# w_down in eleven pieces, wider spacing of four output tiles, an earlier FFN gate

## What was changed

The w_down load is cut into eleven pieces of two pairs' rows (0.52 MB as stored on chip), issued behind pairs 8 to 18, each waiting only for what lay in its own place. The output tiles 12 to 15 move from hook steps 4, 6, 8, 10 (two steps are a pair) to 4, 7, 10, 13, and the transposes of the last h2 quarter from steps 13 to 16 to steps 16 to 19. The rows and weights of the FFN gate lie in the product buffer's slots 10 to 21 instead of in w_down's place, are loaded behind pair 2 instead of pair 8, and its four pieces are computed behind pairs 4 to 7 instead of 9 to 12. The state load `STF` moves from pair 8 to pair 10. Of the first gate's four pieces, two move from mixer item 6 to item 7.

```diff
--- before.py
+++ after.py
@@ -458,8 +458,15 @@
     assert cur[0] <= x_end
     cur[0] = x_end
     WDN = alloc([128, NPAIR, D], BF16)
-    ROWB2 = WDN[:, 18:20, :].rearrange("p a n -> p (a n)").bitcast(F32)
-    ROWG2 = WDN[:, 20:22, :].rearrange("p a n -> p (a n)").bitcast(F32)
+    gt_flat = GT_.rearrange("p a n -> p (a n)")
+
+    def in_gt(i, n):
+        ap = gt_flat[:, i * G2COLS:i * G2COLS + n]
+        lo = place[id(GT_)][0] + 2 * i * G2COLS
+        return ap, lo, lo + 2 * n
+    ROW2, row2_lo, row2_hi = in_gt(10, 4 * D)
+    ROWB2, ROWG2 = ROW2[:, 0:2 * D].bitcast(F32), ROW2[:, 2 * D:4 * D].bitcast(F32)
+    PG2, pg2_lo, pg2_hi = in_gt(14, 4 * KC * 256)
     STF = alloc([128, NCH, 32], F32)
     STFP = alloc([128, NCH, 2], F32)
     print("SBUF bytes/partition: phase1 %d, phase2 %d of %d" % (p1_end, cur[0], ARENA_BYTES))
@@ -1057,8 +1064,8 @@
             PW_item((n - 1) // 4, (n - 1) % 4)
         if n == 9:
             PWS_item()
-        if n == 6:
-            for p in range(4):
+        if n in (6, 7):
+            for p in (2 * (n - 6), 2 * (n - 6) + 1):
                 gate1[p]()
                 if p < 2:
                     ada_load(2, p + 2)
@@ -1110,6 +1117,8 @@
     def g_alias(i):
         lo = place[id(GT_)][0] + i * 2 * G2COLS
         regs = overlap(lo, lo + 2 * G2COLS, p1x)
+        if i >= 10:
+            regs = regs + [r_rows2] + r_pg2
         r_g[i].alias(regs)
         r_gs[i // 2].alias(regs)
     for rr in r_usb + r_tsb:
@@ -1118,15 +1127,15 @@
     r_corr = R("corr")
     r_stf = R("stf")
     r_stfp = [R("stfp%d" % ch) for ch in range(NCH)]
-    r_wdnq = [R("wdn%d" % q) for q in range(4)]
-    s_wdnq = [new_sem("wdnq%d" % q) for q in range(4)]
-    def p1y():
-        for rr in r_wdnq + [r_stf, r_rows2] + r_stfp + r_pada[0:4]:
-            rr.alias(r_wout + [r for c in range(4) for r in r_by[c]] + r_bys + [r_gt1] + r_xn2)
+    r_wdn = [R("wdn%d" % q) for q in range(NPAIR // 2)]
+    r_pg2 = [R("pg2_%d" % p) for p in range(4)]
+    p1y = ([(WOUT, r_wout), (BY[0], r_by[0] + r_by[3]), (BY[1], r_by[1]), (BYS, r_bys), (GT1P, [r_gt1]), (GT1S, [r_gt1])] +
+           [(ap, [rr]) for ap, rr in zip(XN2, r_xn2)])
 
     def load_wdn(q):
-        i0, i1 = q * 6, min(NPAIR, (q + 1) * 6)
-        dma1("pool", flat(WDN[:, i0:i1, :]), wdn_d[:, i0 * D:i1 * D], writes=[r_wdnq[q]], sem=s_wdnq[q])
+        lo = place[id(WDN)][0] + q * 4 * D
+        r_wdn[q].alias(overlap(lo, lo + 4 * D, p1y))
+        dma1("pool", flat(WDN[:, 2 * q:2 * q + 2, :]), wdn_d[:, 2 * q * D:(2 * q + 2) * D], writes=[r_wdn[q]])
 
     def fw_of(kk, c):
         return VECS[:, V_FW + kk * NCH + c:V_FW + kk * NCH + c + 1]
@@ -1285,29 +1294,32 @@
             h2_all(2)
             samp_tr_ev(6, XNS, r_xns, G2T, S2T, [r_g2, r_s2], H2B, 1024, r_h2s)
             state_out()
-        if k in (4, 6, 8, 10):
-            t = 10 + k // 2
+        if k in (4, 7, 10, 13):
+            t = 12 + (k - 4) // 3
             o_tile(t, next_pair())
             b2(t)
-        if k in (13, 14, 15, 16):
-            h2_T(3, k - 13, 6 + k % 2, "act")
+        if k in (16, 17, 18, 19):
+            h2_T(3, k - 16, 6 + k % 2, "act")
         i = k // 2
         if k % 2 == 0:
             return
-        if i == 8:
-            p1y()
+        if i == 2:
+            r_rows2.alias(overlap(row2_lo, row2_hi, p1x))
             K.dma("sp", lambda e: [e.dma_start(out=ROWB2, in_=rows_d[2:3, :].to_broadcast([128, D])),
                                    e.dma_start(out=ROWG2, in_=rows_d[3:4, :].to_broadcast([128, D]))], next_misc(), 2, writes=[r_rows2])
+            for p in range(4):
+                ap = PG2[:, p * KC * 256:(p + 1) * KC * 256]
+                r_pg2[p].alias(overlap(pg2_lo, pg2_hi, p1x))
+                dma1("pool", ap.rearrange("p (a n) -> p a n", a=2), ada_src(5, p), writes=[r_pg2[p]])
+                ada[(5, p)] = (ap.rearrange("p (k n) -> p k n", n=256), r_pg2[p])
+        if 4 <= i < 8:
+            gate2[i - 4]()
+        if i == 10:
+            for rr in [r_stf] + r_stfp:
+                rr.alias([r for ap, regs in p1y for r in regs])
             dma1("sp", flat(STF), stf_d, writes=[r_stf])
-            for p in range(4):
-                dma1("pool", PADA[p].rearrange("p (a k) n -> p a (k n)", k=4), ada_src(5, p), writes=[r_pada[p]])
-                ada[(5, p)] = (PADA[p], r_pada[p])
-        if 9 <= i < 13:
-            gate2[i - 9]()
-        if i in (13, 14, 16, 18):
-            q = (13, 14, 16, 18).index(i)
-            r_wdnq[q].alias([r_rows2] + r_pada)
-            load_wdn(q)
+        if 8 <= i < 19:
+            load_wdn(i - 8)
 
     tok = {}
 
@@ -1322,7 +1334,7 @@
             for hb in range(2):
                 K.op("pe", mm_part(PS[0:rows, b + hb, :], [GT_[:, i, g0:g0 + rows] for i in range(i0, i1)],
                                    [WDN[:, i, hb * 512:(hb + 1) * 512] for i in range(i0, i1)], n == 0, n == 2),
-                     reads=rg + (r_wdnq[0:2] if n == 0 else r_wdnq[2:4]), writes=[r_ps[b + hb]])
+                     reads=rg + r_wdn[i0 // 2:(i1 + 1) // 2], writes=[r_ps[b + hb]])
         tok[t] = (b, load_x(t, y_d, reads=[r_yd[t]]))
 
     def down_b(t):
```

## The computation

```python
mod = (jax.nn.silu(c) @ w_ada + b_ada)[:, None, :]            # (B, 1, 6*D)
sh1, sc1, gt1, sh2, sc2, gt2 = jnp.split(mod, 6, axis=-1)
h = rmsnorm(x, g_pre_mix) * (1 + sc1) + sh1
proj = h @ w_in                                                # v_pool | x_conv | B | C
...
mix = jnp.concatenate([y_pool, y_conv], axis=-1) @ w_out
x = x + gt1 * rmsnorm(mix, g_post_mix)
h2 = rmsnorm(x, g_pre_ffn) * (1 + sc2) + sh2
up = h2 @ ffn_w_up                                             # (B, T, 2*D_FF), D = 1024, D_FF = 2816
ffn_in = jnp.concatenate([ffn_buf, up], axis=1)
a, b = jnp.split(causal_dwconv(ffn_in, ffn_conv_w), 2, axis=-1)
f = (jax.nn.silu(a) * b) @ ffn_w_down
x = x + gt2 * rmsnorm(f, g_post_ffn)
```

## Where the time went without the edit

| | |
|---|---|
| time, median of 3 runs | 776.26 us (775.28 to 776.65) |
| the profiled execution's own time | 774.03 us |
| its span (slowest core, core 6) | 772.5 us |
| span of the other cores | 764.2 to 772.4 us |
| TensorE matmul busy | 697.8 us, 90% |
| VectorE busy | 502.4 us, 65% |
| ScalarE busy | 346.7 us, 45% |
| GpSimd busy | 210.0 us, 27% |
| chain that ended last | TensorE 73%, DMA 14%, VectorE 4% |

### One profiled run, no edit

The page is one execution under the profiler, slowest core; times in us unless marked ns, Lnnn a source line. Parts: engine busy times, 40 slices in busy tenths (PEclk is TensorE's granted clock), DMA queues, the critical chain, the costliest instruction groups (busy, mean ns, idle before and its releaser), DMA issues.

```text
span 772.5 us, 12026 instructions; the slowest of 8 cores (764.2 to 772.5 us)
## 1 busy us (share of the span) xinstructions
PE 697.8 (90%) x4020; PEld 339.9 (44%) x4096; DVE 502.4 (65%) x660; ACT 346.7 (45%) x617; POOL 210.0 (27%) x252
## 2 busy tenths in 40 slices
PE   0269879998998999899998999999999999999995
PEld 0234445454544444345443444444444444444442
DVE  1247847788887898878975722228888888833222
ACT  2236725464647878673443421125455454521111
POOL 4202100001100222253443410005667667540000
PEclk9979989999999999999999999999999999999999
DMA  8999995288834876569499923334543444013211
GB/s 157 209 196 248 191 201 75 81 194 163 191 109 141 167 194 144 133 155 174 72 158 168 173 71 109 109 110 109 81 74 67 71 73 77 1 41 137 109 68 41
DMA packets 29293, 97.37 MB, mean 126 GB/s; under 512 B 4160, under 2 KB 4672, under 8 KB 28592
## 3 DMA queue, kind: packets, MB, share of 16 engines
q0 software_dynamic: 16272, 54.96, 42.1%
q1 hardware_dynamic: 12960, 41.65, 16.0%
HBM read 125.51 MB, written 18.92 MB: 187 GB/s over the span
## 4 chain that ended last, share of the span: by engine, by line
PE 73%; DMA 14%; DVE 4%; issue 4%; ACT 3%; POOL 1%; DVEq 0%; ACTq 0%; POOLq 0%
PE ps L796 44%; PE ps L298 21%; PE ps L289 5%; DMA arena<-w_ada 5%; DMA arena<-w_in_p 5%; DMA arena<-w_up 3%; PE ps L763 2%; PE ps L306 1%; ACT arena L714 1%; POOL arena L536 1%; ACT arena L555 1%; DVE arena L952 1%; DVE arena L1187 0%; DVE arena L988 0%; DVE arena L841 0%
## 5 line engine op out<-in xcount | busy, mean ns | idle before, releaser
L796 PE MATMUL ps<-arena 128*128 128x512 bf16 (+1 forms) x2347 | 436.2, 344 | 18.0 <-DMA arena<-w_in_p 5.8
L796 PEld LDWEIGHTS ps<-arena 128*128 128x128 bf16 x2400 | 201.1, 98 | 243.0 <-issue 25.8
L298 PE MATMUL ps<-arena 128*128 128x512 bf16 (+1 forms) x734 | 161.2, 380 | 0.7
L1187 DVE SCALAR_TENSOR_TENSOR arena<-ps,arena 128x1023 f32<-128x1023 f32 x88 | 112.6, 1279 | 42.9 <-ACT arena L1185 42.9
L1201 POOL TENSOR_TENSOR arena<-arena 128x1024 bf16<-128x1024 f32 x44 | 103.5, 2353 | 98.6 <-DVE arena L1191 52.9
L1191 DVE SCALAR_TENSOR_TENSOR arena<-ps,arena 128x1022 f32<-128x1022 f32 x88 | 112.8, 1282 | 9.5 <-DVE arena L1187 0.5
L298 PEld LDWEIGHTS ps<-arena 128*128 128x128 bf16 (+1 forms) x748 | 73.6, 99 | 88.0 <-issue 0.4
L562 DVE RECIPROCAL arena<-arena 128x1 f32<-128x1 f32 (+1 forms) x68 | 10.8, 159 | 135.5 <-ACT arena L557 132.3
L555 ACT ACTIVATE arena<-ps 128x1024 f32<-128x1024 f32 (+1 forms) x34 | 34.8, 1023 | 140.9 <-PE ps L298 127.5
L1185 ACT ACTIVATE arena<-ps,arena 128x1024 f32<-128x1024 f32 x88 | 97.5, 1108 | 0.0
L289 PE MATMUL ps<-arena 128*128 128x512 bf16 (+1 forms) x279 | 66.6, 379 | 2.7 <-DVE arena L562 1.3
(11 more groups left out here) (86 smaller groups left out, 412.9 us busy)
## 6 DMA issues: line engine op xcount, KB each, us to landing
arena<-w_up POOLq DMA_DIRECT2D x44, 512.0 KB, 6.7
y<-arena SPq DMA_DIRECT2D x32, 512.0 KB, 2.7
arena<-w_ada POOLq DMA_DIRECT2D x24, 512.0 KB, 12.9
arena<-x SPq DMA_DIRECT2D x22, 512.0 KB, 8.2
arena<-y SPq DMA_DIRECT2D x16, 512.0 KB, 3.5
arena<-x POOLq DMA_DIRECT2D x10, 512.0 KB, 26.4
arena<-w_down POOLq DMA_DIRECT2D x3, 1536.0 KB, 25.9
arena<-w_in_j POOLq DMA_DIRECT2D x4, 768.0 KB, 39.9
```

Source lines behind the costliest of these rows:

```text
L298: inst = e.matmul(out_ap, lhs_list[i], rhs_list[i], start=(first and i == 0), stop=(last and i == n - 1))
L796: inst = e.matmul(o_, l_, r_, start=st, stop=sp_)
L1187: K.op("dve", lambda e: e.scalar_tensor_tensor(tv[:, 1:1024], psv[:, 0:1023], fw_of(1, c), tv[:, 1:1024], ALU.mult, ALU.add), reads=rp + [ ...
```

## Timing with the edit

The edit hardly moved the run time (-0.37%).

| | before | after |
|---|---|---|
| time, median of 7 runs each | 775.28 us (774.47 to 776.65) | 772.43 us (771.47 to 774.05) |
| ratio after / before | | 0.9963, 95% interval 0.9951 to 0.9975 |
| the profiled execution's own time | 774.03 us | 772.18 us |
| its span (slowest core) | 772.5 us (core 6) | 770.6 us (core 3) |
| chain that ended last: TensorE, DMA | 73%, 14% | 77%, 10% |

The kernel is 2.85 us faster, 0.37%.

What follows compares the result with a forecast made beforehand. The prediction took TensorE to bound the kernel in the first FFN group, with gains only where it is not full. It summed 776.3 - 4.5 - 1.5 = 770.3, said 771.0 us, range 767.5 to 774.8.

Steps and rivals of the forecast that it cites:

- The wait for w_up: 400 to 415 us: TensorE waits 3.0 us for w_up behind a 1.5 MB w_down piece; with slower matmuls, 4.5 us saved.
- the slower matmuls behind it: 400 to 415 us: 49 matmuls at 246 ns instead of 213, granted clock 0.89; the wait also cost 1.6 us.
- backlog: FFN pairs after the change: one w_up and one w_down piece take 6.3 us, a pair 6.8 us, so no backlog.
- Tiles and FFN gate: 296 to 324 us: wider tile spacing, with gate pieces among the same pairs, saves 1.5 of 5.1 us TensorE idle time.
- the rival: Gate weights at pair 2 delay loads or stores while VectorE holds PSUM banks in pairs 4 to 7: 779 us; slower 0.10.
- the waits for the eviction of output tiles: 296 to 324 us: TensorE's idle 5.1 us read as waiting on VectorE's eviction of output tiles, 3.0 and 2.0 us.
- The first gate's move: Mixer items 6 and 7: moving two first-gate pieces one item later was taken as nothing.
- The gate weights in the queue at pair 2: Pair 2: 2.1 MB, 12.5 us in the queue, should pass because w_up is loaded three pairs, over 20 us, ahead.

Runs made afterwards that it cites:

- the first comparison: The changed kernel against the kernel before on the first chip, median of 7 runs each: 772.4 against 775.3 us, ratio 0.9963.

## Afterwards

### Why the prediction's range and main cause held and two terms of its sum failed

**The wait for w_up: right, and the main cause.** The prediction said that big w_down pieces in the one queue delay w_up, that the wait (3.0 us) and the slower matmuls behind it (1.6 us) go away, and that 4.5 us would be saved on the slowest core. Measured from pair 14 to pair 20, that core takes 46.0 us before, and every core takes 41.5 us after: 4.6 us off the slowest core and 3.0 us off the mean core. The lower clock behind the wait is real but not general: on the slowest core and one other it took 1.6 and 1.7 us beyond the wait, on the other six nothing (within 0.2 us). The cores that lost most there were the slowest ones, so the metric gets the larger number. With w_down in eleven pieces alone, still loaded from pair 13 on in the otherwise unchanged kernel, the ratio to the kernel before was 0.9924, beside 0.9932 for the whole change on the same chip. With four pieces put back into the changed kernel the ratio was 0.9956 and up to 1.9 us of waiting came back. The prediction's picture of a backlog was too coarse: with small pieces the DMA engines are just as full (share 1.02 to 1.05), but no w_up piece stands behind 3 MB of w_down issued within 1.1 us. The w_up piece that stood there landed 23 us after its issue; with the eleven pieces alone the piece of the same pair, behind 1.5 MB, took 13 us.

**Tiles and FFN gate: failed.** The prediction said "I count 1.5 us saved of the 5.1" from wider spacing of the output tiles with the FFN gate among the same pairs. Measured from pair 3 to pair 14, it is 0.1 us on the mean core (99.7 to 99.6), and 0.6 us on cores at full clock. The 5.1 us of idle time at 296 to 324 us did vanish, but 4.5 us of waits stand behind them: TensorE waits 2.8 us for a gate piece's last vector work and 1.7 us for evictions, and the clock was the lower one on five cores in part of the stretch, before on two. With the gate computed behind pairs 6 to 9 the same stretch took 95.4 us instead of 99.6, and the ratio to the kernel before was 0.9897. With the tiles close together again, and the gate at pairs 4 to 7, it took 100.9 us, ratio 0.9963. So the spacing is worth 1 to 2 us beside the gate, and the gate at pairs 4 to 7 instead of 6 to 9 costs 4 us in that stretch. The prediction had named this way ("VectorE, with gates and output tiles together, holds PSUM banks back in pairs 4 to 7"), but only as the rival, and its sum kept a gain. It also took the waits for the eviction of output tiles. They follow the scalings of these tiles, which VectorE does in 2.5 to 2.8 us beside a GpSimd product and in 0.75 us otherwise; a gate multiply took 2.40 instead of 0.43 us in the same way ahead of the 2.8 us wait.

**The first gate's move: failed.** The prediction said "Moving two first-gate pieces one item later I take as nothing". That move alone on the kernel before gave a ratio of 1.0021 (1.0008 to 1.0033), 1.6 us; undoing it in the changed kernel took 2.2 us off on the same chip, 770.5 against 772.8. The prediction gave no reason for its nothing, and the program's scheduler orders all later work of the mixer by modelled times. The order of the output tiles' matmuls changed, and the stretch from the first gate to the FFN took 141.4 us against 140.2 on the mean core, with 5.5 us of idle time against 4.6 and a clock of 0.976 against 0.981. Which wait begins the loss is not shown.

**The sum.** Forecast: 4.5 + 1.5 = 6.0, written as 771 us from 776.3, a gain of 5.3. Measured: 772.4 us, inside the range of 767.5 to 774.8, but a gain of only 2.85, about half. The terms come out as 4.6 for the slowest core's part, 0.1 to 0.6 for tiles and gate, and 1.6 lost by the first gate's move. That this makes about 3 must not be taken as exact: the terms come from single executions and from more than one chip, and on two other chips the same change gained 4.5 us (ratios 0.9932 and 0.9938). Why it gains less on the chip of the first comparison is open. That the range held owes something to luck: both failed terms went the same way, and the kernel before measured 775.3 in the longer comparison, 1.0 less than the number that the forecast started from. The gate weights in the queue at pair 2 cost nothing that the stretch from pair 0 to 3 shows (39.6 and 39.4 us), as forecast.

What stays open: how much of the w_down gain is the size of the pieces and how much their spread, and how much of the waits around the output tiles comes from VectorE and GpSimd meeting. No kernel here has all of the good parts together.

### What to carry to other kernels

Where the transfers of one queue land in the order of issue, as GpSimd's weight loads did here between 375 and 435 us, look at what stands ahead of each piece of the stream that feeds the critical engine, not at how full the queue is: the same bytes in 0.5 MB pieces, spread over the pairs, cost nothing where 1.5 MB pieces cost up to 4.6 us. When idle time is filled by spreading one kind of vector work, keep other vector work out of the pairs it spreads into, and see whether a vector operation that takes longer than its kind runs beside one on GpSimd. And where a scheduler orders the program, an edit can cost time far from where it stands; compare both traces over the whole length and on all cores, by marks on the engine that sets the time.

### What the runs showed of the hardware

A VectorE operation that reads and writes SBUF alone can be held until a GpSimd operation ends. The gate's 128x256 multiply takes 0.43 us at other times; beside GpSimd's product it took 2.40 (timelines of VectorE and GpSimd, kernel after, slowest core):

```profile
333.95 0.43 DVE L776 TENSOR_TENSOR arena<-arena 128x256 f32<-128x256 f32 x1
...
341.99 2.40 DVE L776 TENSOR_TENSOR arena<-arena 128x256 f32<-128x256 f32 x1
```

```profile
341.77 2.34 POOL L1210 TENSOR_TENSOR arena<-arena 128x1024 bf16<-128x1024 f32 x1 [7.46 <-DVE arena L1200]
```

It ends at 344.4, just after GpSimd's 344.1. The kernel before shows the same with a 128x1024 scaling of an output tile, 2.54 us from 295.73 beside a GpSimd product from 295.36, where others took 0.75. The Trainium skill, page "GPSIMD Engine Reference", section "Specifications", says that GpSimd's SBUF interfaces are shared with VectorE, with contention for VectorE instructions that run in a 2-port mode or have two SBUF inputs; these traces agree, with some 2 us for each of these meetings. The multiply has two such inputs; the scaling has one tensor input, and whether it runs in a 2-port mode no run here shows. Of TensorE's longest wait (2.84 us) the held multiply makes some 2 us, an estimate from 2.40 less 0.43; the wait ends with the gate piece's last multiply.

After that wait TensorE ran at a lower granted clock. The windows of two cores of the kernel after, core 3 first, then core 1:

```profile
346.00:354.00 8.00, 8.00 (x40) 3.51 (x38) 5.62 (x5) 4.91 (x7) 2.34 (x1) 0.79 0.64 123
```

```profile
346.00:354.00 8.00, 8.00 (x51) 4.13 (x49) 6.06 (x5) 6.99 (x11) 3.48 (x3) 1.00 0.56 133
```

The mean of 0.79 is a mix of the two levels, 2.4 and 1.2 GHz. Both cores had the 2.8 us wait just before, and only one fell. From pair 3 to 14, three cores took 98.6 us at a granted clock of 1.00, four 100.3 and one 99.8 at a mean of 0.983: the same wait costs up to 1.7 us more on some cores than on others.

The Trainium skill, page "DMA: Bandwidth & Descriptors", section "Bandwidth", advises batching DMAs to 1 MiB or more. For this stream no loss by smaller pieces is seen: with the engines full the core moved 161 to 179 GB/s with w_down pieces of 0.5 MB, and with pieces of 1.5 MB in the kernel before 165 and 168 GB/s (388 to 400 and 400 to 415 us).
